# Bias matmuls of the compressed scores shared by two heads, and the compressed weighted values ordered by key chunk

**Profile.** The page is one execution under the profiler, slowest core; times in us unless marked ns, Lnnn a source line. Parts: engine busy times, 40 slices in busy tenths (PEclk is TensorE's granted clock), DMA queues, the critical chain, the costliest instruction groups (busy, mean ns, idle before and its releaser), DMA issues.

```text
span 1722.6 us, 39798 instructions; the slowest of 8 cores (1714.9 to 1722.6 us)
## 1 busy us (share of the span) xinstructions
PE 1544.1 (90%) x14288; PEld 881.7 (51%) x14440; DVE 735.9 (43%) x1616; ACT 933.7 (54%) x1279; POOL 203.5 (12%) x259
## 2 busy tenths in 40 slices
PE   5999998788788888787878789999999999999997
PEld 2566556555555555555555554444444444444443
DVE  2333333355667675646464632332340440540522
ACT  4455453388888999897979792332330330330311
POOL 4001103001111010101010102222100000000000
PEclk9999999988999999898979899999999999999999
DMA  9543347722323232323142567110366366365443
GB/s 182 136 114 114 112 109 109 110 45 42 64 41 64 44 66 46 59 43 66 27 71 33 95 160 227 49 50 25 105 176 209 111 186 193 118 183 164 147 148 122
DMA packets 156418, 179.32 MB, mean 104 GB/s; under 512 B 62273, under 2 KB 124538, under 8 KB 154052
## 3 DMA queue, kind: packets, MB, share of 16 engines
q1 hardware_dynamic: 132016, 129.31, 26.5%
q0 software_dynamic: 23984, 47.22, 16.8%
q10 hardware_dynamic: 228, 0.22, 0.1%
HBM read 192.05 MB, written 48.53 MB: 140 GB/s over the span
## 4 chain that ended last, share of the span: by engine, by line
PE 66%; ACT 13%; issue 7%; DVE 5%; DMA 4%; SPq 1%; POOL 1%; DVEq 0%; ACTq 0%; POOLq 0%
PE pair L1015 64%; ACT arena L935 11%; DMA arena<-w1v 1%; DMA arena<-wkv 1%; DVE arena L1531 1%; DMA arena<-h_own 1%; PE pair L1024 1%; DVE arena L1583 1%; DMA arena<-pev 1%; ACT arena L1011 1%; ACT arena L1005 1%; ACT arena L946 1%; PE pair L1261 1%; DMA arena<-xf 1%; DVE arena L1601 0%
## 5 line engine op out<-in xcount | busy, mean ns | idle before, releaser
L1015 PE MATMUL pair<-arena 128*128 128x512 bf16 (+9 forms) x13572 | 1507.5, 271 | 146.9 <-ACT arena L935 75.7
L1015 PEld LDWEIGHTS pair<-arena 128*128 128x128 bf16 (+2 forms) x13724 | 836.3, 100 | 788.6 <-issue 251.8
L935 ACT ACTIVATE arena<-pair 128x1024 bf16<-128x1024 f32 x620 | 597.7, 1033 | 85.7 <-PE pair L1015 81.6
L967 ACT ACTIVATE arena<-pair 128x512 f32<-128x512 f32 x128 | 76.0, 597 | 315.4 <-PE pair L1015 312.6
L1727 DVE SCALAR_TENSOR_TENSOR arena<-pair,arena 128x512 bf16<-128x512 f32 x128 | 87.9, 690 | 116.5 <-ACT arena L967 116.5
L1531 DVE TENSOR_TENSOR arena<-arena 128x528 bf16<-128x528 bf16 x272 | 114.2, 457 | 2.6 <-ACT arena L927 1.9
L1690 DVE TENSOR_TENSOR arena<-pair,arena 128x512 f32<-128x512 f32 x32 | 20.5, 685 | 199.4 <-PE pair L1015 199.4
L824 POOL DMA_DIRECT2D wf_bf<-wf x64 | 31.7, 496 | 344.6 <-ACT arena L935 340.4
L955 ACT ACTIVATE arena<-pair 128x512 f32<-128x512 f32 x32 | 19.1, 597 | 92.2 <-PE pair L1015 92.2
L1710 DVE TENSOR_TENSOR arena<-pair,arena 128x512 f32<-128x512 f32 x32 | 22.1, 691 | 109.8 <-PE pair L1015 109.7
L844 POOL TENSOR_TENSOR arena<-arena 128x512 bf16<-128x512 f32 x32 | 40.5, 1264 | 140.3 <-DVE arena L1713 140.3
(11 more groups left out here) (145 smaller groups left out, 753.8 us busy)
## 6 DMA issues: line engine op xcount, KB each, us to landing
arena<-wf_bf SPq DMA_DIRECT2D x256, 128.0 KB, 3.7
arena<-wf_bf SPq DMA_DIRECT2D x128, 256.0 KB, 4.3
arena<-xf SPq DMA_DIRECT2D x32, 512.0 KB, 4.1
wf_bf<-wf POOLq DMA_DIRECT2D x64, 256.0 KB, 4.6
arena<-xo SPq DMA_DIRECT2D x16, 512.0 KB, 5.8
out<-arena SPq DMA_DIRECT2D x15, 512.0 KB, 6.0
h_own<-arena POOLq DMA_DIRECT2D x8, 512.0 KB, 4.6
q_own<-arena POOLq DMA_DIRECT2D x8, 512.0 KB, 3.0
```

Of the source, the lines that this page charges most:

```text
L935: e.activation(Pts[n % 9], scores(u)[:, :], AF.Exp, scale=SCALE).then_inc(*e_ex.up(u))
L967: e.activation(sqr[n % 2], up_bank(stl, ffc)[:, 0:512], AF.Square).then_inc(*g_sq.up(n))
L1015: return e.matmul(o, lhsT, rhs, start=first, stop=last, skip_group_check=True)
```

**Timings so far.**

| | before |
|---|---|
| time, median of three | 1725.88 us (1724.16 to 1725.94) |
| time of the profiled execution | 1724.18 us |
| its span | 1722.6 us |
| TensorE matmul busy | 1544.1 us (90%) |
| ScalarE busy | 933.7 us (54%) |
| VectorE busy | 735.9 us (43%) |
| TensorE on the chain that ended last | 66% |
| ScalarE on it | 13% |

**Task.**

```python
def block(args):
    i, qi = args                       # one of 32 blocks of 128 query tokens
    qpos = i * Q_BLOCK + jnp.arange(Q_BLOCK)
    s = jnp.einsum('bgrqd,bgcd->bgrqc', qi, kc).astype(jnp.float32) * SCALE
    bias = tbl_heads[:, rel_bucket(qpos[:, None] - cmp_end[None, :])].reshape(G, R, Q_BLOCK, nc)
    p_cmp = masked_softmax(s + bias, cmp_end[None, :] <= qpos[:, None])
    o_cmp = jnp.einsum('bgrqc,bgcd->bgrqd', p_cmp.astype(vc.dtype), vc)
    imp = jnp.einsum('bgrqc,cs->bgqs', p_cmp, overlap)
    ...
```

**Patch.** The two matmuls of queries and compressed keys of a `c_qk` step now come first, and each of the three bias parts is then one matmul for both heads, whose output has two stretches of the bank (256 columns apart) and whose moving operand is two heads of `BA3`. In `c_pv` the loop over key chunks is the outer one and the loop over the four heads the inner one.

```diff
--- before.py
+++ after.py
@@ -1246,11 +1246,12 @@
                 elif g != SEQ[0]:
                     e.wait_ge(*k_on.at((earlier(g), 1)))
                 o = bank(6 + pr)
+                h = grp * 4 + pr * 2
                 for rr in range(2):
-                    h = grp * 4 + pr * 2 + rr
-                    mm(e, o[:, rr * 256:rr * 256 + ncol], QA[buf(g)][r0:r0 + 64, h, :], KCc[r0:r0 + 64, 0:ncol], rr == 0, False)
-                    for part in range(3):
-                        i_ = mm(e, o[:, rr * 256 + c_lo:rr * 256 + ncol], identb, BA3[:, part, h, k_lo:k_lo + nk], False, part == 2)
+                    mm(e, o[:, rr * 256:rr * 256 + ncol], QA[buf(g)][r0:r0 + 64, h + rr, :], KCc[r0:r0 + 64, 0:ncol], rr == 0, False)
+                near = o.rearrange("p (r c) -> p r c", r=2)[:, :, c_lo:ncol]
+                for part in range(3):
+                    i_ = mm(e, near, identb, BA3[:, part, h:h + 2, k_lo:k_lo + nk], False, part == 2)
                 i_.then_inc(*k_qk.up((g, grp, pr)))
             elif kind == "c_tr":
                 grp = s[2]
@@ -1264,9 +1265,9 @@
                 grp = s[2]
                 nch = 1 if g < 8 else 2
                 e.wait_ge(*k_eT.at((g, grp)))
-                for r in range(4):
-                    for ch in range(nch):
-                        nk = min(128, 16 * g + 15 - 128 * ch)
+                for ch in range(nch):
+                    nk = min(128, 16 * g + 15 - 128 * ch)
+                    for r in range(4):
                         i_ = mm(e, bank(7)[:, r * 64:r * 64 + 64], eT[0:nk, r, ch, :], VCA[0:nk, ch, grp, :], r == 0 and ch == 0, False)
                 i_.then_inc(*k_pv.up((g, grp)))
             elif kind == "c_pn":
```

**Estimate beforehand.** The prediction took TensorE and ScalarE to share the attention, neither full. Of 8 to 13 us freed on TensorE, about 45% returns, 4 to 6 us; it took 4.7 us, giving 1721.2 us, range 1715.5 to 1726.

**After the run.** The kernel now needs 1.0% less time.

The kernel is faster by about 1%: the ratio of after to before is 0.9895, with a 95% interval from 0.9875 to 0.9916. On the 1725.37 us of before, the median when both were timed together, that is 18.1 us (14.5 to 21.6). The median after is 1709.37 us.

What follows compares the result with a forecast made beforehand.

Steps and rivals of the forecast that it cites:

- shares the chain with ScalarE: Attention, 600 to 860 us: the chain of waits is TensorE's for 38.3% and the exponential's for 31.4%; neither engine is full.
- 192 removed matmuls: The 64 c_qk steps: five matmuls each for eight, saving 0.12 to 0.21 us a step, 8 to 13 us of TensorE.
- The 80 ns: Bias matmuls: 28.9 us for 360 over the span, taken as the upper price of one, row changes included.
- The order of the weighted values: The c_pv loop order: removes no instruction and changes no shapes, so worth 0 to 1 us.
- About 45% of what TensorE is freed of comes back: Attention: at about 45% of the chain, 8 to 13 us freed on TensorE becomes 4 to 6 us.
- The clock or the shifted order: Attention rival: chain goes over to the exponentials, or granted clock 0.91 falls a little; ends at 1727 us, no separate chance.

**Why the prediction was wrong.**

The prediction said 1721.2 us with a range of 1715.5 to 1726, a gain of 4.7 us from the removed bias matmuls. The kernel gained 18.1 us (14.5 to 21.6). Its direction was right, its size and its cause were not.

**The main cause of the gain is the changes of row count on TensorE.** In the compressed scores each head's matmul has 64 rows of weights and the bias matmuls have 128. TensorE takes 0.08 to 0.1 us longer each time it goes from one to the other: a 25-column matmul of 128 rows is followed by its like after 25 ns and by a 64-row one after 106 ns. Inside the old step the rows went 64, 128, 64, 128, three changes; with both heads' matmuls first there is one, so two fewer in each of 64 steps. With those of the weighted values, a core's attention has 738 changes between 64 or fewer rows and more, where it had 910. With that order alone, and as many instructions as before, the kernel gained 9.0 us (5.9 to 11.9). With the shared bias matmuls alone, and the changes kept, no gain is resolved (-6.0 to 5.5); without a single time of 1743.12 us it would be about 2.6 us. With the old order and number, but 128 rows in all matmuls of the step (the scores are then other values, the work is the same), it gained 13.3 us (9.1 to 17.3).

The Trainium skill, page TensorEngine Tiling (Array Packing), section Tiling Modes, states that changing the tiling mode, and not only the tile, drains TensorE, and lists modes of 128, 64 and 32 rows. The trace agrees as far as it can show it: 15, 31, 47 and 63 rows next to 128 all cost about 100 ns a change, and 79 or more cost none. What TensorE does in these 100 ns no record of the trace shows.

Point by point:

- *TensorE is what the change acts on, and in the attention it shares the chain with ScalarE.* Right. The attention became 19.4 us shorter (median of the cores) and the rest stayed as it was.
- *Each of 192 removed matmuls costs 50 to 80 ns, its weight load included, so a c_qk step gets 0.12 to 0.21 us shorter.* Wrong in its cause, and near in its sum by luck. The step got 0.23 us shorter (593 to 364 ns), just above that range, but of that the order gave 158 ns (593 to 435) and the sharing 67 to 71 (435 to 364 with the order, 593 to 526 without it). A removed matmul is worth 25 ns less some columns, not 50 to 80. The 80 ns were the group's busy time over its number, which is the union of overlapping lengths: three matmuls of 180 ns that start 25 ns apart, the first a little earlier, cover 0.24 us. The prediction did see that changes between 64 and 128 rows go as well, and gave them no price of their own, as one already in the 80 ns. They weren't: the 80 ns come from three matmuls of 128 rows behind each other, and the change stands between them and their neighbours, as a distance of starts, which the group means don't show. The Trainium skill, page TensorE: Matmul & The Clock Gate, part 1, states that start to start never drops below about 25 ns however few the columns. The trace agrees, with 25 ns for 25 columns.
- *The order of the weighted values is worth 0 to 1 us, since no instruction goes.* Wrong. For four of the sixteen query blocks the second key chunk has 15 to 63 rows, and head by head that made seven changes in eight matmuls, 131 to 136 ns apart; by chunk there is one. That part alone gained 4.5 us (2.6 to 6.2), and with the old order but at least 96 rows in the second chunk the gain was 3.5 us (0.9 to 5.9).
- *About 45% of what TensorE is freed of comes back.* Wrong; with the weighted values it is what made the sum too small. TensorE's busy time in the attention fell by 24.7 us and the attention became 20 us shorter, so about four fifths came back. The share of a chain of waits was taken for the share of time that comes back. But TensorE's waits for the exponential grew by only 3.3 us, and ScalarE's idle time fell by 15.1 us, of 83.1. A likely reason is that these steps lie between the score matmuls that ScalarE waits for, so that the place counts and not the average; it is read from the program and the waits, and no run isolates it.
- *The clock or the shifted order could turn it to 1727 us.* It didn't. The granted clock in the attention went from 0.914 to 0.930 (median of the cores), so up and not down. The gaps were read at a granted clock of 1.0 in both kernels, so it doesn't make them. How much of the 18.1 us the small rise carries was not isolated, but the matmuls outside the changed steps kept TensorE busy for only 3.1 us less (489.4 to 486.3).

What stays open: with the change in the compressed scores alone the kernel gained 10.2 us, with that in the weighted values alone 4.5 us, and with both 18.1 us. Whether the missing 3.4 us are an effect of both or the width of the intervals wasn't tested.

**What to carry to other kernels.**

Look at the rows of the weights in a sequence of small matmuls, and put those of equal rows next to each other, or fill them up with zeros to the common count: here each change between 64 or fewer rows and 79 or more cost as much as three to four 25-column matmuls. Filling up isn't free everywhere: where this kernel has two 64-row matmuls on opposite halves of the rows behind each other, they start 3 ns apart (128 columns, at 983.89 us of before on core 6), which 128 rows would lose. And 738 changes are left in the attention of after; what they could still give was not tested. Read the price of a small matmul from the distance of starts in one step, not from a group's busy time over its number or its mean length. And take the share of a chain of waits as no measure of what comes back: see whether the freed engine's waits grow.

**What the runs showed of the hardware.**

The price of a row change hardly depends on the clock: on core 2 of before the c_pv matmuls with a change were 131 to 136 ns apart at a granted clock of 1.0 and 161 to 165 ns at 0.5, where their like without a change were 28 to 32 and 53 ns apart. That is about 0.1 us in both. It hardly depends on the number of rows either: next to 128 rows, 15 cost the same as 63 (131 to 136 ns both). It doesn't depend on the columns in front of it either: in before a 512-column matmul of 128 rows is followed by its like after 216 ns and by a 64-row one after 309 ns. And 128 rows were not slower than 64: with all 128 rows a c_qk step of 255 columns had its matmuls 108 to 119 ns behind a main one, as with 64 rows (109).
